# Query and key projection of layer 1 written out turned, with the rotation on turned heads

## The chip, the cores and the metric

The program runs on one core of a Trainium2 chip. The metric is device microseconds of one execution. TensorE is called PE here (its weight loads PEld), VectorE DVE, ScalarE ACT, GpSimd POOL and SyncE SP.

## The reference

One step of a two-layer backbone over 512 sample tokens and 128 prompt tokens, width 2048. Layer 0 is a gated MLP beside grouped attention, layer 1 is differential attention. The part that matters is layer 1, for the sample tokens:

```python
z = h @ w_in                                   # 2048 x 8192: q, k, v, g
q = q.reshape(b_, t, C_HEADS, 2, C_QK_DIM)     # 16 heads, two maps of 64
k = k.reshape(b_, t, C_HEADS, 2, C_QK_DIM)
qr = rope_2d(q, row, col)
k_all = jnp.concatenate([rope_2d(k, row, col), ctx_k], axis=1)
s = jnp.einsum('bqhmd,bshmd->bhmqs', qb, k).astype(F32) * scale
p = jax.nn.softmax(s, axis=-1)
w = (p[:, :, 0] - lam * p[:, :, 1]).astype(v.dtype)
o = rms_norm(einsum('bhqs,bshe->bqhe', w, v), sub_g) * (1 - LAMBDA_INIT_1)
```

`rope_2d` turns pairs of elements that lie 16 apart inside each half of 32 of a map. Prompt tokens are not rotated.

## The kernel before

Every product is made of three: each float32 operand is split in a high and a low part (`x_hi` by ACT, `x_lo` by DVE), and hi*hi, hi*lo and lo*hi are added up in PSUM. The weights stream by in chunks of 512 columns. For a chunk, `project_tile` goes over 16 row tiles `kt`, and for each over 5 token tiles `t` (4 of the sample, 1 of the prompt). Such a step is a **slot**: three 128x512 matmuls at L645 with 128 tokens of `hT` held as the weights and 512 columns of `w_hi` or `w_lo` moving. A chunk has 80 slots and ends in five PSUM banks as tokens x columns. ACT copies them to `stage` (L970), POOL stores them to `z1` in DRAM.

Layer 1 has 16 such chunks: q, k and v of four heads each, in four groups, and four of the gate g. The attention of a head is woven into the slots of later chunks: `ORDER1` lists its steps, `AT1` the slot of each. Groups 0 to 2 (heads 0 to 11) take 60 slots a head, three chunks for four heads; heads 12 to 15 take one gate chunk each, their slots stretched by 6/5. Each of PE, ACT and DVE walks through the same list in its own program order: PE by slots, ACT and DVE by `kt`, behind the split of the weight tile two ahead (`w_hi` L952, `w_lo` L1370).

The steps are T (PE turns blocks, ACT takes the high part at L862 or L864, DVE the low part at L1246 or L1248), S (scores of one map and 128 queries: PE L540, DVE the maximum L1255, ACT exp L878), P (products with v), B (the output turned back, DVE L1294). S0 is the first S, S8 the ninth. In a head the first three T turn four query blocks (T0), four key blocks (T1), and the prompt's query, the cached key and the prompt's key (T2). ACT writes q twice, so T0 is four copies of 64x512, T1 two, T2 four of 64x128 and two of 64x256; DVE has two, two and four. T0 goes to one PSUM bank, T1 and T2 to those of the scores.

`t_ready` is PE's signal to ACT, `t_hi` ACT's to DVE, `t_free` DVE's back to PE. S0 waits until `t_free` of T2.

Between its own steps DVE calls `next(before)`: one piece of the norm of the head before (`norm_out`), at each step except some. The pieces are three empty ones, a start with three small operations, three rounds of three small operations (the last with L1223, a 128x640 product) and L1226, another, behind which `o_done` lets POOL store that head.

POOL loads q, k and the cached key of head h+1 as soon as PE has done T2 of head h, waits for the first products of head h, and rotates (`rotate_head`, L1817 to L1824): four operations each for q and k, then `roped`.

Of the kernel before, what the change touches and what calls it, by code (L numbers as in the profile page):

```python
# [82 lines left out]
AT0T = [0, 2, 4, 7, 11, 15, 18, 20, 23, 25, 28, 30, 32, 34, 39, 41, 43, 46, 48, 49, 52, 54, 58, 61, 63, 67, 70]  # L83
AT1 = [0, 1, 2, 9, 13, 17, 21, 25, 29, 30, 32, 34, 36, 38, 40, 41, 43, 44, 46, 49, 51, 53, 55, 56, 58, 59]

# [9 lines left out]
class Layer:  # L95


    def __init__(self, n, heads, maps, order):
        self.order = order
        self.n, self.heads, self.maps = n, heads, maps  # L100
        self.dk = P // maps
        self.scale = self.dk ** -0.5
        self.n_scores = maps * TT
        self.n_turn = 10
        self.n_bank = 13

# [7 lines left out]
def kernel_program(nc, a, outs):  # L114
# [4 lines left out]
    with ctx:  # L119
# [382 lines left out]
        def attention_pe(pe, L, h, order=None, tiles=(), fresh=True):  # L502
# [12 lines left out]
            def turn(q, blocks):  # L515

                bank = turn_bank(q)
                if bank == TURN:
                    bank_free(q)
                else:  # L520
                    pe.wait_ge(s.s_exp, h * NS + 1)
                if q == (3 if tiles else 2) and L.n == 0:
                    pe.wait_ge(mod_free, 9 if isinstance(h, int) and h == 7 else h + 3)
                for n, src in enumerate(blocks):
                    last = nc.tensor.transpose(ps[:, bank, n * P:(n + 1) * P], src, ident)  # L525
                last.then_inc(s.t_ready, 1 if fresh or q != 1 else 2)

# [30 lines left out]

            r = n = p = b = q = 0
            for kind in order or L.order:  # L560
                if kind == "T":
                    if r == 0:
                        pe.wait_ge(s.roped, h + 1)
                        blocks = [q_in[:, t, :] for t in range(TS)]
# [24 lines left out]
                elif kind == "S":  # L589
                    if n == 0:  # L590
                        pe.wait_ge(s.t_free, h * NF + 4)
                    if n < TS * L.maps:
# [29 lines left out]
        def _(pe):  # L622
# [12 lines left out]

            def project_tile(c, n, kt, step=None, F=None):

# [3 lines left out]
                for t in range(TT):  # L641
                    if kt == 0:
                        pe.wait_ge(acc_free, n * 5 + (t + 1))
                    for i, (x, w) in enumerate(((hT_hi, w_hi), (hT_hi, w_lo), (hT_lo, w_hi))):
                        last = nc.tensor.matmul(ps[:, t, :], x[:, kt, t * P:(t + 1) * P], w[:, kt % RING, :],  # L645
                                                start=(kt == 0 and i == 0), stop=(kt == KT - 1 and i == 2))
                    if kt == KT - 1:
                        last.then_inc(acc_ready, 1)
                    elif t == TT - 1:
                        last.then_inc(w_used, 1)  # L650
                    if step is not None:
                        step(kt * TT + t)
# [20 lines left out]

            def project_chunk(c, n, step=None, F=None, by_tiles=False):

# [6 lines left out]
                for kt in range(BY_TILES if by_tiles else KT):  # L682
                    if F is not None and kt + FEED < KT:
                        feed_turn(F, kt + FEED)
                        if kt == 0:
                            run_idle(3)
                    project_tile(c, n, kt, step, F)
                if by_tiles:
# [133 lines left out]

            project_chunk(C_L1, 15, F=2)
            with pe.Fori(1, 3) as i:
                project_chunk(i + C_L1, i + 15)
            for g in range(3):
                steps = chain([attention_pe(pe, L1, g * 4 + x) for x in range(4)])
                for n in range(3):
                    project_chunk(g * 3 + (C_L1 + 3 + n), g * 3 + (18 + n), stepper(steps, pace1, n))
                finish(steps)  # L830
# [20 lines left out]
        def attention_act(act, L, h, order=None, last_head=False, fresh=True, next_fresh=False):  # L851
# [3 lines left out]
            def turn(r, pieces):  # L855

                act.wait_ge(s.t_ready, h * NT + (r + 1))
                for (c0, c1), dst, *rows in pieces:
# [48 lines left out]
            else:  # L907
# [5 lines left out]
                      + w_pieces + w_pieces + [[((0, P), wT[0][:, 0, 0:P])]])  # L913
            r = n = p = 0
            for kind in order or L.order:
# [319 lines left out]
        def attention_dve(dve, L, h, order=None, tiles=(), last_head=False, before=None, fresh=True, next_fresh=False):  # L1235
# [3 lines left out]
            def turn(r, pieces):  # L1239

                dve.wait_ge(s.t_hi, h * NT + (r + 1))
                for (c0, c1), hi, lo, *rows in pieces:
# [72 lines left out]
            spatial_norms = [norm_spatial(dve, x, tile) for x, tile in enumerate(tiles)]  # L1315
            r = n = p = b = u = 0
            normed = spatial = 0
# [449 lines left out]
        def _(pool):  # L1767
# [5 lines left out]
            def z_at(l, i):  # L1773
                return z_d[l][i] if isinstance(i, int) else z_d[l][bass.ds(i, 1)].squeeze(0)

            def load_qk(L, h):

                s = S[L.n]
                if L.n == 0:
                    q = z_at(0, h // KV_HEADS + 1)[:, :, bass.ds((h % KV_HEADS) * P, P)]  # L1780
                    pool.dma_start(q_in[:, :, :], q).then_inc(s.qk_in, 16)
                    return
                q, k = (z_at(1, h // 4 * 3 + n)[:, :, bass.ds((h % 4) * P, P)] for n in range(2))
                ck = a["cache_k1"][0].rearrange("t h m d -> t (h m d)")[:, bass.ds(h * P, P)]
# [21 lines left out]
            def rotate_head(L, h, with_keys=True):  # L1806
# [287 lines left out]
def shape_constants():  # L2094
# [10 lines left out]
    for l, dk in enumerate((128, 64)):  # L2105
# [51 lines left out]
```

## Time and profile before

| | us |
|---|---|
| median of 3 runs (lowest, highest) | 2500.37 (2499.3, 2503.16) |
| the profiled execution | 2499.64 |
| its span | 2498.1 |
| PE busy | 2400.8 (96%) |
| DVE busy | 1603.1 (64%) |
| ACT busy | 895.1 (36%) |
| POOL busy | 357.8 (14%) |
| PE's share of the chain that ended last | 67% |
| DVE's and ACT's share of it | 15%, 7% |

Busy time of PE counts pipelined matmuls from issue to end, so neighbours overlap and a mean duration (405 ns at L645) is longer than the distance between two starts. Distances between starts are what adds up to time. The mean granted TensorE clock is 0.993.

### The profile page before, as it was taken

The page shows a single profiled execution, that of the slowest core. Times are in us where ns is not written, and L with a number is a line of the kernel's source. Part 1 is how long each engine was busy: PE and PEld are TensorE (multiplying, and loading weights), DVE is VectorE, ACT ScalarE, POOL GpSimd, SP SyncE. Part 2 cuts the span into 40 slices and gives each one's busy share as a digit, 9 for nine tenths or more (in the row PEclk, how much of TensorE's full clock was granted, in tenths as well). Part 3 has the DMA queues.
Part 4 walks back from the last instruction along what each step waited for, and adds up shares of the span by engine and source line. Part 5 has one row for each costly group of instructions (what it writes and reads, how often), then busy time and mean ns, then how long its engine had stood idle before and what let it go on. Part 6 is the DMA issues. An engine that isn't in the chain of part 4 may idle for free.

```text
span 2498.1 us, 35853 instructions
## 1 busy us (share of the span) xinstructions
PE 2400.8 (96%) x11782; PEld 1947.5 (78%) x11782; DVE 1603.1 (64%) x2908; ACT 895.1 (36%) x2020; POOL 357.8 (14%) x411
## 2 busy tenths in 40 slices
PE   5999999999999999999999999999999999999996
PEld 2588888888888778878877787778777888877885
DVE  5457776788785467666355666666666666564876
ACT  3222333332332222222244454444444444432223
POOL 0002011121110110000122212222222212101000
PEclk8999999999999999999999999999999999999998
DMA  9955445555443766534332323333233333347666
GB/s 364 353 183 169 151 150 162 166 180 171 141 148 131 252 207 205 205 127 156 117 105 85 114 89 95 101 104 108 77 100 98 110 103 101 106 154 236 202 198 227
DMA packets 164439, 390.39 MB, mean 156 GB/s; under 512 B 14576, under 2 KB 15216, under 8 KB 159312
## 3 DMA queue, kind: packets, MB, share of 16 engines
q1 hardware_dynamic: 135680, 259.57, 32.3%
q0 software_dynamic: 28624, 129.12, 15.2%
q8 instruction: 72, 1.18, 0.2%
q14 instruction: 63, 0.52, 0.1%
HBM read 328.21 MB, written 62.78 MB: 157 GB/s over the span
## 4 chain that ended last, share of the span: by engine, by line
PE 67%; DVE 15%; ACT 7%; DVEq 5%; issue 4%; DMA 1%; SPq 1%; ACTq 0%; POOL 0%; POOLq 0%
PE ps L645 53%; PE ps L549 4%; DVE w_lo L1370 3%; DVE small L1255 3%; PE ps L540 3%; PE ps L525 2%; ACT w_hi L952 1%; DVE ada_sum L1400 1%; DVE work L1270 1%; DVEq L1470 1%; PE ps L661 1%; DVEq L1253 1%; PE ps L632 1%; PE ps L715 1%; ACT q_low_hi L864 1%
## 5 line engine op out<-in xcount | busy, mean ns | idle before, releaser
L645 PE MATMUL ps<-w_hi,hT_hi 128*128 128x512 f32 x2760 | 1118.9, 405 | 5.6 <-DVE hT_lo L1475 3.3
L645 PE MATMUL ps<-w_hi,hT_lo 128*128 128x512 f32 x2760 | 1080.2, 391 | 0.0
L645 PE MATMUL ps<-w_lo,hT_hi 128*128 128x512 f32 x2760 | 1078.1, 391 | 0.0
L645 PEld LDWEIGHTS ps<-w_hi,hT_lo 128*128 128x128 f32 x2760 | 518.1, 188 | 114.0
L645 PEld LDWEIGHTS ps<-w_hi,hT_hi 128*128 128x128 f32 x2760 | 519.9, 188 | 109.5 <-DVE hT_lo L1475 9.5
L1370 DVE TENSOR_TENSOR w_lo<-w_raw,w_hi 128x512 fp32r<-128x512 f32 x544 | 394.8, 727 | 313.7 <-ACT w_hi L952 306.8
L645 PEld LDWEIGHTS ps<-w_lo,hT_hi 128*128 128x128 f32 x2760 | 520.2, 188 | 86.8 <-issue 1.4
L952 ACT CAST w_hi<-w_raw 128x512 fp32r<-128x512 f32 x544 | 335.3, 619 | 438.2 <-PE ps L645 432.7
L1400 DVE SCALAR_TENSOR_TENSOR ada_sum<-w_raw,cond,ada_sum 128x512 f32<-128x512 f32 x480 | 357.4, 786 | 31.5 <-issue 7.9
L1255 DVE TENSOR_REDUCE small<-ps 128x1 f32<-128x640 f32 (+1 forms) x200 | 143.7, 718 | 62.1 <-PE ps L540 47.3
L878 ACT ACTIVATE work<-ps,small 128x640 f32<-128x640 f32 (+1 forms) x120 | 85.3, 711 | 248.5 <-DVE small L1255 248.5
L1246 DVE TENSOR_TENSOR wT_lo<-ps,wT_hi 128x512 fp32r<-128x512 f32 (+2 forms) x168 | 93.4, 556 | 105.7 <-ACT wT_hi L862 103.8
L862 ACT CAST wT_hi<-ps 128x512 fp32r<-128x512 f32 (+2 forms) x168 | 80.5, 479 | 212.0 <-PE ps L525 211.6
L525 PEld LDWEIGHTS ps<-consts,work 128*128 128x128 f32 x732 | 89.5, 141 | 52.6 <-DVE wT_lo L1246 15.6
L525 PE MATMUL ps<-consts,work 128*128 128x128 f32 x732 | 121.0, 276 | 5.5 <-DVE work L1294 3.0
L1817 POOL TENSOR_TENSOR rope_a<-work,tables 128x512 f32<-128x512 f32 x42 | 58.5, 1393 | 332.8 <-DVE work L1294 165.1
L878 ACT ACTIVATE third<-ps,small 128x640 f32<-128x640 f32 x64 | 51.0, 796 | 144.1 <-DVE small L1255 144.1
L1851 POOL DMA_DIRECT2D z<-stage x27 | 15.8, 584 | 464.4 <-ACTq L973 360.7
L540 PE MATMUL ps<-kT_hi,qT_hi 128*128 128x320 f32 (+1 forms) x216 | 66.7, 314 | 14.9 <-ACT third L878 9.6
L549 PE MATMUL ps<-wT_hi,v_hi 128*128 128x256 f32 (+1 forms) x264 | 73.9, 280 | 2.2 <-DVE wT_lo L1246 2.0
L549 PE MATMUL ps<-wT_hi,v_lo 128*128 128x256 f32 (+1 forms) x264 | 74.5, 282 | 0.0
L549 PE MATMUL ps<-wT_lo,v_hi 128*128 128x256 f32 (+1 forms) x264 | 74.4, 282 | 0.0
(201 smaller groups left out, 2232.8 us busy)
## 6 DMA issues: line engine op xcount, KB each, us to landing
w_raw<-in_w_in_dram SPq DMA_DIRECT2D x208, 512.0 KB, 3.9
w_raw<-in_w_ada_dram SPq DMA_DIRECT2D x256, 256.0 KB, 2.9
z<-stage POOLq DMA_DIRECT2D x27, 1280.0 KB, 5.1
w_raw<-in_w_out_dram SPq DMA_DIRECT2D x64, 512.0 KB, 4.4
work<-z POOLq DMA_DIRECT2D x60, 320.0 KB, 3.9
work<-in_w_ada_dram SPq DMA_DIRECT2D x24, 512.0 KB, 11.6
w_raw<-in_w_ada_dram SPq DMA_DIRECT2D x24, 512.0 KB, 11.5
work<-o POOLq DMA_DIRECT2D x8, 1280.0 KB, 7.1
```

Source lines behind the costliest of these rows:

```text
L525: last = nc.tensor.transpose(ps[:, bank, n * P:(n + 1) * P], src, ident)
L540: last = nc.tensor.matmul(ps[:, SC + b, 0:w], x[:, q0:q0 + P], y[:, k0:k0 + w], start=(i == 0), stop=(i == len(passes) - 1))
L549: last = nc.tensor.matmul(ps[:, TURN, 0:width], vv[x][:, vt, :], wT[y][:, k, 0:width], start=(k == 0 and i == 0), stop=(k == len(tiles) - ...
L645: last = nc.tensor.matmul(ps[:, t, :], x[:, kt, t * P:(t + 1) * P], w[:, kt % RING, :], start=(kt == 0 and i == 0), stop=(kt == KT - 1 and ...
L862: last = nc.scalar.copy(dst, src)
L878: nc.scalar.activation(dst if src.ndim == 2 else dst.rearrange("p (b w) -> p b w", b=2), src, ACT.Exp, bias=small[:, 20 + m:21 + m], accum ...
L952: nc.scalar.copy(w_hi[:, kt % RING, :], w_from(c, kt)).then_inc(w_hi_ready, 1)
L1246: last_op = nc.vector.tensor_tensor(lo, src, hi, ALU.subtract)
L1255: nc.vector.tensor_reduce(small[:, 20 + m:21 + m], src, AX_X if src.ndim == 2 else mybir.AxisListType.XY, ALU.max, negate=True).then_inc(s ...
L1370: nc.vector.tensor_tensor(w_lo[:, kt % RING, :], w_from(c, kt), w_hi[:, kt % RING, :].bitcast(F32), ALU.subtract).then_inc(w_lo_ready, 1)
L1400: last = nc.vector.scalar_tensor_tensor(ada_sum[:, k, :], w, c, ada_sum[:, k, :], ALU.mult, ALU.add)
L1817: nc.gpsimd.tensor_tensor(rope_a[:, :], flat, rope_c[:, :], ALU.mult)
```

## The change

Of each of the eight q and k chunks of layer 1, the first four slots of a row tile hold 128 columns of the weights and move all 512 sample tokens, so that the four banks end as four turned heads, 128 elements x 512 tokens. The prompt's slot stays as it was. `z1` keeps that layout. A DMA from DRAM to DRAM (`swap_halves`) makes a copy `z_swapped` in which each 16 rows have changed places with their neighbours. POOL loads q and k of a head and both swapped copies, and the rotation multiplies them by turned tables and adds. T0 and T1 fall away: ACT and DVE split q and k from SBUF. `next_qk` waits for `t_free` in place of `t_ready`. Core of the diff:

```diff
-ORDER1 = ["T", "T", "T", "S", "S", "S", "S", "S", "S", "T", "S", "T", "S", "T", "S", "P", "S", "B", "T", "T",
+ORDER1 = ["T", "S", "S", "S", "S", "S", "S", "T", "S", "T", "S", "T", "S", "P", "S", "B", "T", "T",
...
-AT1 = [0, 1, 2, 9, 13, 17, 21, 25, 29, 30, 32, 34, 36, 38, 40, 41, 43, 44, 46, 49, 51, 53, 55, 56, 58, 59]
+AT1 = [0, 9, 13, 17, 21, 25, 29, 30, 32, 34, 36, 38, 40, 41, 43, 44, 46, 49, 51, 53, 55, 56, 58, 59]
...
+        self.skip = 0 if maps == 1 else 2
+        self.n_turn = 10 - self.skip
+        self.n_bank = 13 - self.skip
...
+        q_flat = work[:, 0:NTOK]
+        k_flat = work[:, NTOK:2 * NTOK]
...
+        zs_d = dram("z_swapped", (8, P, TS * NC))
...
-                bank = turn_bank(q)
+                bank = turn_bank(q + L.skip)
...
-            r = n = p = b = q = 0
+            r = L.skip
+            n = p = b = q = 0
             for kind in order or L.order:
                 if kind == "T":
+                    if r == L.skip:
+                        pe.wait_ge(s.roped, h + 1)
...
-                        pe.wait_ge(s.t_free, h * NF + 4)
+                        pe.wait_ge(s.t_free, h * NF + 4 - L.skip)
...
-                        last = nc.tensor.matmul(ps[:, t, :], x[:, kt, t * P:(t + 1) * P], w[:, kt % RING, :],
+                        if turned_out and t < TS:
+                            held, moving = w[:, kt % RING, t * P:(t + 1) * P], x[:, kt, 0:TS * P]
+                        else:
+                            held, moving = x[:, kt, t * P:(t + 1) * P], w[:, kt % RING, :]
+                        last = nc.tensor.matmul(ps[:, t, :], held, moving,
...
-            project_chunk(C_L1, 15, F=2)
-            with pe.Fori(1, 3) as i:
-                project_chunk(i + C_L1, i + 15)
+            project_chunk(C_L1, 15, F=2, turned_out=True)
+            project_chunk(C_L1 + 1, 16, turned_out=True)
+            project_chunk(C_L1 + 2, 17)
...
-                    project_chunk(g * 3 + (C_L1 + 3 + n), g * 3 + (18 + n), stepper(steps, pace1, n))
+                    project_chunk(g * 3 + (C_L1 + 3 + n), g * 3 + (18 + n), stepper(steps, pace1, n), turned_out=n < 2)
...
-                act.wait_ge(s.t_ready, h * NT + (r + 1))
+                if L.n == 1 and r == L.skip:
+                    act.wait_ge(s.roped, h + 1)
+                    for src, moves in sample_pieces:
+                        for dst, m, to, scale in moves:
+                            x = src[64 * m:64 * m + 64, 0:TS * P]
+                            dst = dst[64 * to:64 * to + 64, 0:TS * P]
+                            if scale == 1.0:
+                                nc.scalar.copy(dst, x)
+                            else:
+                                nc.scalar.activation(dst, x, ACT.Copy, scale=scale)
+                act.wait_ge(s.t_ready, h * NT + (r + 1 - L.skip))
...
+            sample_pieces = [(q_flat, [((qT, q_low)[m][0], m, to, L.scale) for m in range(2) for to in (m, 1 - m)]),
+                             (k_flat, [(kT[m], m, m, 1.0) for m in range(2)])]
...
-                dve.wait_ge(s.t_hi, h * NT + (r + 1))
+                dve.wait_ge(s.t_hi, h * NT + (r + 1 - L.skip))
+                if L.n == 1 and r == L.skip:
+                    for m, z in enumerate((qT, q_low)):
+                        rows = slice(64 * m, 64 * m + 64)
+                        nc.vector.scalar_tensor_tensor(z[1][rows, 0:TS * P], q_flat[rows, 0:TS * P], L.scale,
+                                                       z[0][rows, 0:TS * P].bitcast(F32), ALU.mult, ALU.subtract)
+                    for m in range(2):
+                        nc.vector.tensor_tensor(kT[m][64 - 64 * m:128 - 64 * m, 0:TS * P], k_flat[64 * m:64 * m + 64, 0:TS * P],
+                                                kT[m][64 * m:64 * m + 64, 0:TS * P].bitcast(F32), ALU.subtract)
...
+            def zs_at(g, n):
+                i = g * 2 + n
+                return zs_d[i] if isinstance(i, int) else zs_d[bass.ds(i, 1)].squeeze(0)
+            def swap_halves(g, n):
+                src = z_at(1, g * 3 + n)[:, 0:TS, :].rearrange("(x s j) t n -> s x j (t n)", s=2, j=16)
+                dst = zs_at(g, n).rearrange("(x s j) n -> s x j n", s=2, j=16)
+                for k in range(2):
+                    pool.dma_start(dst[1 - k], src[k]).then_inc(z_swapped, 16)
...
-                q, k = (z_at(1, h // 4 * 3 + n)[:, :, bass.ds((h % 4) * P, P)] for n in range(2))
                 ck = a["cache_k1"][0].rearrange("t h m d -> t (h m d)")[:, bass.ds(h * P, P)]
-                for dst, src in ((q_in[:, :, :], q), (k_in[:, :, :], k), (ck_in[:, :], ck)):
-                    pool.dma_start(dst, src).then_inc(s.qk_in, 16)
+                pool.dma_start(ck_in[:, :], ck).then_inc(s.qk_in, 16)
+                for n, (flat, swapped) in enumerate(((q_flat, rope_a), (k_flat, rope_b))):
+                    z = z_at(1, h // 4 * 3 + n)
+                    turned = z[:, 0:TS, :].rearrange("p t n -> p (t n)")[:, bass.ds((h % 4) * NC, NC)]
+                    pool.dma_start(flat[:, 0:TS * P], turned).then_inc(s.qk_in, 16)
+                    pool.dma_start(flat[:, TS * P:NTOK], z[:, TS, bass.ds((h % 4) * P, P)]).then_inc(s.qk_in, 16)
+                    pool.dma_start(swapped[:, :], zs_at(h // 4, n)[:, bass.ds((h % 4) * NC, NC)]).then_inc(s.qk_in, 16)
...
-                    wait(s.qk_in, h * 48 + 48)
+                    wait(s.qk_in, h * 112 + 112)
+                    for flat, swapped in ((q_flat, rope_a), (k_flat, rope_b)):
+                        z = flat[:, 0:TS * P]
+                        nc.gpsimd.tensor_tensor(z, z, rope_c[:, :], ALU.mult)
+                        nc.gpsimd.tensor_tensor(swapped[:, :], swapped[:, :], rope_s[:, :], ALU.mult)
+                        pool.drain()
+                        nc.gpsimd.tensor_tensor(z, z, swapped[:, :], ALU.add)
+                    pool.drain().then_inc(s.roped, 1)
+                    return
...
-                wait(S[L.n].t_ready, h * L.n_turn + (3 - L.n_turn))
+                if L.n == 0:
+                    wait(S[0].t_ready, h * L.n_turn + (3 - L.n_turn))
+                else:
+                    wait(S[1].t_free, h * L.n_bank + (2 - L.n_bank))
...
+                swap_halves(0, n)
+            wait(z_swapped, 64)
...
+                    if x == 3:
+                        wait(z_swapped, g * 64 + 128)
...
+                    if 0 < x < 3:
+                        swap_halves(g + 1, x - 1)
...
-            rope[l, n] = tab.reshape(TS, P, P).transpose(1, 0, 2).reshape(P, TS * P)
+            rope[l, n] = tab.reshape(TS, P, P).transpose(1, 0, 2).reshape(P, TS * P) if l == 0 else tab.T
```

PE at the start of a head in group 0 to 2 of layer 1, before (L525 are the transposes T0, T1, T2, `work` holds `q_in` and `k_in`):

```order
L525 MATMUL ps<-consts,work 128x128 x4
L645 MATMUL ps<-w_hi,hT_hi 128x512
L645 MATMUL ps<-w_lo,hT_hi 128x512
L645 MATMUL ps<-w_hi,hT_lo 128x512
L525 MATMUL ps<-consts,work 128x128 x4
L645 MATMUL ps<-w_hi,hT_hi 128x512
L645 MATMUL ps<-w_lo,hT_hi 128x512
L645 MATMUL ps<-w_hi,hT_lo 128x512
L525 MATMUL ps<-consts,work 128x128 x3
```

And now (L530 is T2, L656 a projection matmul):

```order
L530 MATMUL ps<-consts,work 128x128 x3
L656 MATMUL ps<-hT_hi,w_hi 128x512
L656 MATMUL ps<-hT_hi,w_lo 128x512
L656 MATMUL ps<-hT_lo,w_hi 128x512
```

T0 and T1 are gone, and T2 stands one slot behind the head's start in place of three.

ACT at the start of a head, before, from the split of a weight tile on:

```order
L952 CAST w_hi<-w_raw 128x512
L864 ACTIVATE qT_hi<-ps 64x512 x2
L864 ACTIVATE q_low_hi<-ps 64x512 x2
L862 CAST kT_hi<-ps 64x512
L862 CAST kT_lo<-ps 64x512
L864 ACTIVATE qT_hi<-ps 64x128 x2
L864 ACTIVATE q_low_hi<-ps 64x128 x2
```

And now, where `work` at L877 and L875 is the rotated head in SBUF:

```order
L976 CAST w_hi<-w_raw 128x512
L877 ACTIVATE qT_hi<-work 64x512 x2
L877 ACTIVATE q_low_hi<-work 64x512 x2
L875 CAST kT_hi<-work 64x512
L875 CAST kT_lo<-work 64x512
L885 ACTIVATE qT_hi<-ps 64x128 x2
L885 ACTIVATE q_low_hi<-ps 64x128 x2
```

The copies are the same in number and order; the first six read SBUF.

DVE in the middle of a head, before (L1223 and L1226 are the two products of `norm_out`, L1255 the maxima of S6 and S7):

```order
L1143 SCALAR_TENSOR_TENSOR small<-small 128x5
L1223 TENSOR_TENSOR work<-work,small 128x640
L1370 TENSOR_TENSOR w_lo<-w_raw,w_hi 128x512
L1246 TENSOR_TENSOR wT_lo<-ps,wT_hi 128x512
L1255 TENSOR_REDUCE small<-ps 128x1
L1265 RECIPROCAL ssq<-ssq 128x2
L1267 SCALAR_TENSOR_TENSOR small<-ssq,small 128x1
L1270 SCALAR_TENSOR_TENSOR work<-third,small,work 128x640
L1226 TENSOR_TENSOR work<-work,gsub 128x640
L1246 TENSOR_TENSOR wT_lo<-ps,wT_hi 128x512
L1370 TENSOR_TENSOR w_lo<-w_raw,w_hi 128x512
L1255 TENSOR_REDUCE small<-ps 128x1
```

And now at the same rows (L1247 and L1250 are those products, L1287 a maximum):

```order
L1302 SCALAR_TENSOR_TENSOR work<-third,small,work 128x640
L1163 TENSOR_TENSOR small<-small 128x5
L1165 SCALAR_TENSOR_TENSOR small<-small 128x5
L1167 SCALAR_TENSOR_TENSOR small<-small 128x5
L1278 TENSOR_TENSOR wT_lo<-ps,wT_hi 128x512
L1163 TENSOR_TENSOR small<-small 128x5
L1165 SCALAR_TENSOR_TENSOR small<-small 128x5
L1167 SCALAR_TENSOR_TENSOR small<-small 128x5
L1247 TENSOR_TENSOR work<-work,small 128x640
L1403 TENSOR_TENSOR w_lo<-w_raw,w_hi 128x512
L1287 TENSOR_REDUCE small<-ps 128x1
L1250 TENSOR_TENSOR work<-work,gsub 128x640
```

Both products moved down: the first now stands between the split of T's weights (L1278) and the maximum of S7, the second behind that maximum.

## Rows read from the trace of the kernel before

**Rows 1.** Heads 8 to 11: PE, PEld, DVE, ACT, POOL busy us, clock, DMA share.
```profile
1722.00:1952.00 230.00, 224.50 (x1147) 183.05 (x1147) 143.38 (x293) 111.93 (x280) 53.17 (x59) 1.00 0.32 98
```

**Rows 2.** Waits of PE, whole span: us in total, times, longest.
```profile
PE ps L540 <- ACT third L878: 9.6, 15, 0.8
```

**Rows 3.** PE in time, start of head 5: start, us, engine, line, operation, idle before.
```profile
1549.93 0.63 PE L525 MATMUL ps<-consts,work 128*128 128x128 f32 x4
...
1552.23 0.49 PE L525 MATMUL ps<-consts,work 128*128 128x128 f32 x3
...
1552.80 0.39 PE L645 MATMUL ps<-w_lo,hT_hi 128*128 128x512 f32 x1
...
1553.95 0.39 PE L645 MATMUL ps<-w_hi,hT_hi 128*128 128x512 f32 x1
...
1557.67 0.41 PE L540 MATMUL ps<-kT_hi,qT_hi 128*128 128x320 f32 x1 [0.15 <-DVE kT_lo L1246]
```

**Rows 4.** ACT in time, start of head 5.
```profile
1548.57 0.27 ACT L938 COPY oT<-ps 128x128 f32<-128x128 f32 x1 [1.41 <-PE ps L549]
1548.73 0.62 ACT L952 CAST w_hi<-w_raw 128x512 fp32r<-128x512 f32 x1
1550.60 1.20 ACT L864 ACTIVATE qT_hi<-ps 64x512 fp32r<-64x512 f32 x2 [1.24 <-PE ps L525]
...
1554.23 0.55 ACT L864 ACTIVATE qT_hi<-ps 64x128 fp32r<-64x128 f32 x2
...
1555.75 0.37 ACT L862 CAST kT_lo<-ps 64x256 fp32r<-64x256 f32 x1
```

**Rows 5.** DVE in time, start of head 5.
```profile
1553.04 0.68 DVE L1248 SCALAR_TENSOR_TENSOR qT_lo<-ps,qT_hi 64x512 fp32r<-64x512 f32 x1 [2.65 <-ACT q_low_hi L864]
...
1556.15 0.28 DVE L1248 SCALAR_TENSOR_TENSOR qT_lo<-ps,qT_hi 64x128 fp32r<-64x128 f32 x1 [0.30 <-ACT kT_lo L862]
...
1557.18 0.43 DVE L1246 TENSOR_TENSOR kT_lo<-ps,kT_lo 64x256 fp32r<-64x256 f32 x1
```

**Rows 6.** ACT in time, start of head 4, at the start of a chunk.
```profile
1493.07 0.62 ACT L952 CAST w_hi<-w_raw 128x512 fp32r<-128x512 f32 x1 [0.16 <-issue]
1493.62 1.20 ACT L864 ACTIVATE qT_hi<-ps 64x512 fp32r<-64x512 f32 x2
```

**Rows 7.** PE in time, S0 of head 4.
```profile
1500.69 0.42 PE L540 MATMUL ps<-kT_hi,qT_hi 128*128 128x320 f32 x1 [0.15 <-DVE kT_lo L1246]
```

**Rows 8.** ACT in time, start of head 14, under a gate chunk.
```profile
2090.21 1.19 ACT L864 ACTIVATE qT_hi<-ps 64x512 fp32r<-64x512 f32 x2
```

**Rows 9.** PE in time, S0 of head 14.
```profile
2097.65 0.30 PE L540 MATMUL ps<-kT_hi,qT_hi 128*128 128x320 f32 x1
```

**Rows 10.** DVE in time, middle of head 4.
```profile
1519.37 0.17 DVE L1139 TENSOR_TENSOR small<-small 128x5 f32<-128x5 f32 x1
...
1520.08 0.82 DVE L1223 TENSOR_TENSOR work<-work,small 128x640 f32<-128x640 f32 x1
1520.82 0.69 DVE L1370 TENSOR_TENSOR w_lo<-w_raw,w_hi 128x512 fp32r<-128x512 f32 x1
...
1527.32 0.82 DVE L1255 TENSOR_REDUCE small<-ps 128x1 f32<-128x640 f32 x1
```

**Rows 11.** PE in time, S8 of head 4.
```profile
1529.18 0.33 PE L540 MATMUL ps<-kT_hi,qT_hi 128*128 128x128 f32 x1 [0.66 <-ACT third L878]
```

**Rows 12.** POOL in time, rotation for head 6.
```profile
1590.38 1.35 POOL L1817 TENSOR_TENSOR rope_a<-work,tables 128x512 f32<-128x512 f32 x1 [5.00 <-PE ps L549]
...
1598.03 1.29 POOL L1824 TENSOR_TENSOR work<-rope_a,work 128x512 f32<-128x512 f32 x1
```

**Rows 13.** PE in time, start of head 6.
```profile
1608.19 0.63 PE L525 MATMUL ps<-consts,work 128*128 128x128 f32 x4
```

**Rows 14.** Groups of instructions by form, layer 1: line, operation, count, busy us, mean ns.
```profile
L952 ACT CAST w_hi<-w_raw 128x512 fp32r<-128x512 f32 x208 | 127.4, 616 | 2.0 <-issue 2.0
...
L862 ACT CAST wT_hi<-ps 128x512 fp32r<-128x512 f32 x64 | 37.5, 586 | 53.0 <-PE ps L525 53.0
```

More of the change, by code:

```diff
@@ L103, in __init__ @@
         self.n_scores = maps * TT
-        self.n_turn = 10
-        self.n_bank = 13
+        self.skip = 0 if maps == 1 else 2
+        self.n_turn = 10 - self.skip
+        self.n_bank = 13 - self.skip
 def chain(parts):
@@ L298, in kernel_program @@
         copied = sem("copied")
+        z_swapped = sem("z_swapped")
         q_cleared = sem("q_cleared")
@@ L525, in turn @@
                     last = nc.tensor.transpose(ps[:, bank, n * P:(n + 1) * P], src, ident)
-                last.then_inc(s.t_ready, 1 if fresh or q != 1 else 2)
+                last.then_inc(s.t_ready, 1 if fresh or q != 1 or L.n == 1 else 2)
             def scores(n, q0, halves):
@@ L557, in back @@
                 last.then_inc(s.b_ready, 1)
-            r = n = p = b = q = 0
+            r = L.skip
+            n = p = b = q = 0
             for kind in order or L.order:
                 if kind == "T":
+                    if r == L.skip:
+                        pe.wait_ge(s.roped, h + 1)
                     if r == 0:
-                        pe.wait_ge(s.roped, h + 1)
                         blocks = [q_in[:, t, :] for t in range(TS)]
@@ L634, in feed_turn, with project_tile @@
                 last.then_inc(turn_ready, 1)
-            def project_tile(c, n, kt, step=None, F=None):
+            def project_tile(c, n, kt, step=None, F=None, turned_out=False):
                 if F is not None:
@@ L672, in run_idle, with project_chunk @@
                     nc.tensor.matmul(ps[:, MOD_ROWS[0], 0:256], ident, consts[:, 0:256], start=True, stop=True)
-            def project_chunk(c, n, step=None, F=None, by_tiles=False):
+            def project_chunk(c, n, step=None, F=None, by_tiles=False, turned_out=False):
                 if F is not None:
@@ L686, in project_chunk @@
                             run_idle(3)
-                    project_tile(c, n, kt, step, F)
+                    project_tile(c, n, kt, step, F, turned_out)
                 if by_tiles:
@@ L913, in attention_act @@
                       + w_pieces + w_pieces + [[((0, P), wT[0][:, 0, 0:P])]])
-            r = n = p = 0
+            sample_pieces = [(q_flat, [((qT, q_low)[m][0], m, to, L.scale) for m in range(2) for to in (m, 1 - m)]),
+                             (k_flat, [(kT[m], m, m, 1.0) for m in range(2)])]
+            r = L.skip
+            n = p = 0
             for kind in order or L.order:
@@ L1315, in attention_dve @@
             spatial_norms = [norm_spatial(dve, x, tile) for x, tile in enumerate(tiles)]
-            r = n = p = b = u = 0
+            r = L.skip
+            n = p = b = u = 0
             normed = spatial = 0
@@ L2084, in _ @@
             free_head(L1, 14)
-            wait(S[1].t_ready, 160)
+            wait(S[1].t_ready, 16 * L1.n_turn)
             load_g(1, 0)
```

## Prediction

> **What bounds the kernel now.** I read the stretches of layer 1 first. PE is busy 224.50 of 230 us there at a granted clock of 1.00, DVE 143.38, ACT 111.93 and POOL 53.17 [rows 1]. So each microsecond of PE's program order counts, and what PE waits for inside a head counts as much. The second view is PE's waits: before the score matmuls it waits 15 times on ACT's exp, 9.6 us in all [rows 2], most of them at S8 as in head 4 [rows 11], and S0 waits on DVE's key split [rows 3, 7]. These two places have no slack. The rest is read from the instructions in order of time around them. I count three kinds of heads: nine that start inside a chunk (1 to 3, 5 to 7, 9 to 11), three that start with one (0, 4, 8), and four under gate chunks (12 to 15).
>
> **PE: what goes.** T0 and T1 are 128 transposes in all. From T0 of head 5 at 1549.93 to T2 at 1552.23 are 2.30 us [rows 3]. The projection matmuls behind follow each other at (1553.95 - 1552.80) / 5 = 0.23 us [rows 3], so the six between T0 and T2 cost 1.38 us. That leaves 0.92 us a head, or 14.7 us in 16 heads.
>
> The mean of one transpose in the profile is 0.276 us, and eight of these would be 2.2 us a head; but they overlap, and only starts add up. The Trainium skill, "TensorE: Matmul & The Clock Gate", section "Part 4: PE-mode transpose", gives about 275 ns for one inside a kernel. Counted as a price that would make 35 us, and by the rows it is 14.7 us, so the trace does not bear it out as a cost in a row of transposes.
>
> The projection matmuls only exchange the held and the moving operand, both 128x128 held and 512 moving as before. I cost that at nothing.
>
> **What PE then waits for: S0.** S0 needs the splits of q and k by ACT and DVE. Before, ACT copies T0, then T1, then T2, signals after each, and DVE follows one step behind: in head 5 ACT starts at 1550.60 and ends with 1555.75 + 0.37 = 1556.12 [rows 4], DVE starts at 1553.04, ends at 1557.18 + 0.43 = 1557.61 [rows 5], and S0 starts at 1557.67 behind it [rows 3]. Now there is one T. Its `t_hi` comes behind all twelve copies of ACT, and DVE's wait for `t_hi` stands ahead of all its eight operations. So the two engines no longer overlap, they add up. DVE's eight take 1557.61 - 1553.04 less 0.30 idle = 4.27 us [rows 5]. ACT's first six take 1554.23 - 1550.60 = 3.63 us and the last six 1.89 us [rows 4]. Read from SBUF, six may be faster: a weight split started 0.55 us before the next copy [rows 6], six of these are 3.3 us. Between 3.3 and 3.63 no row is nearer; I keep both ends and take the middle.
>
> The gain is that ACT need not wait for PE's T0. How much, depends on what holds it ahead. Inside a chunk its last work is the copy of the last product of the head before, released by PE at 1548.57, and one weight split, 1548.73 to 1549.35 [rows 4]. So it can start at 1549.3 in place of 1550.60. The new S0 of head 5 is 1549.28 + 3.3 + 1.89 + 4.27 + 0.06 = 1558.80, or 1549.35 + 3.63 + 1.89 + 4.27 + 0.06 = 1559.20: 1.13 to 1.53 us behind the old 1557.67, and I take 1.3. The 0.92 us of PE is inside these differences, since both are counted from the same slot. At a chunk's start ACT came from the evacuation and did not wait for T0, so nothing is won: 1493.62 [rows 6] + 9.52 to 9.85 is 1503.14 to 1503.47 against 1500.69 [rows 7], 2.45 to 2.78 later, I take 2.6. Under a gate chunk 2090.21 [rows 8] + 9.52 to 9.85 against 2097.65 [rows 9]: 2.1 to 2.4, I take 2.25. Sum: 9 x 1.3 + 3 x 2.6 + 4 x 2.25 = 28.5 us, with ends of 26 and 32.
>
> In the rows of layer 1 a 128x512 cast takes ACT 616 ns from SBUF and 586 ns from PSUM [rows 14], while DVE's split of a weight tile takes 0.69 us from SBUF [rows 10] and that of q 0.68 us from PSUM [rows 5]. The Trainium skill, "VectorE: DVE Perf Modes", section "The TRN2 errata — SBUF-src ops pay a fixed extra latency per instruction", charges ScalarE 52 cycles more for an SBUF source and VectorE 62 cycles fewer. As an estimate by that page six copies lose 0.26 us and DVE's four win 0.26 us: nothing in sum. By the rows only the loss is seen, 0.03 us a copy, 0.2 us a head, 3 us in all. It is inside the range.
>
> **What PE then waits for: S8.** `norm_out` advances by one piece a step. Two steps fewer stand ahead, and of the next steps S2 and S3 are excepted, so every piece comes later: its three empty ones now fall on T, S0 and S1, the third round with the 128x640 product goes from S5 to the T behind S6, and the last product from S6 to S7. At the old place the second is done before the maximum of S7 at 1527.32. S8 at 1529.18 waits 0.66 us for the exp behind that maximum [rows 10, 11]. Now there stand, between S6 and that maximum, two rounds (the second and the third; one is 1520.08 - 1519.37 = 0.71 us) and the product (1520.82 - 1520.08 = 0.74 us) [rows 10], 2.16 us, and L1226 with its drain, about 0.9 us, has gone. The maximum of S7 comes 1.2 us later, and so do its exp and S8. What was taken from S0 to S5 doesn't help, since DVE's wait for weights ahead of S6 ends with ACT. Twelve heads have it: 14.4 us. In the gate heads S8 is natural, six slots more lie between; I take nothing there. Bounds: 0, if the DVE time freed at S5 pulls all forward, and 1.4 x 12 = 17 us.
>
> **What is hidden.** POOL's rotation has six operations of 128x512 instead of four of that and four halves, about the same 9 us: for head 6 it runs from 1590.38 to 1598.03 + 1.29 = 1599.32 [rows 12], and that head begins at 1608.19 [rows 13]. It has 8.9 us of slack. The loads of a head (seven DMAs in place of three) are issued some 6 us later than now, behind DVE, and have until the rotation, 30 us on. The eight swaps of 1 MB follow the stores of q and k, ahead of the fourth head's `next_qk`; behind them on POOL are that load and a store of a head that is not ready for 25 us. `o_done` comes some 4 us later with L1226, and so does the store of the head, whose landing DVE waits for at B0. POOL, which waits for that landing too, went on to rotate 5.00 us behind the store's issue, and not by it but by PE [rows 12], and B0 is later still. So this slack gets thin but may hold: 0 to 0.5 us in twelve heads.
>
> **Sum.** 2499.64 (this execution) + 28.5 + 14.4 = 2542.5 us. This execution lies 0.73 us below the median of 2500.37, so against the median it would be 2543; the small gains that I left at nothing (T waits on PE, S0 and S1 lighter on DVE) make me say 2542.
>
> **Rivals.**
> A: PE's saving shows. If ACT got to a head's copies 2.5 us earlier than I say, or the two engines split faster, S0 would be ready at its slot and PE, busy 97% of these stretches, would only lose work: 2500.4 - 14.7 = 2485.7. For it speaks that PE bounds the stage. Against it: ACT waited 1.41 us for PE's last product [rows 4], it can't be further ahead; and DVE must come behind ACT. It decides from the point where ACT's twelve copies end 2.5 us earlier. 8%.
> B: only S0 is late. The DVE time freed at S5 brings S6 and S7 forward, and `norm_out` costs nothing: 2500.4 + 28.5 = 2529. Likely enough, since DVE has idle time elsewhere. 22%.
> C: both, and `o_free` or a swap late as well: a store 1 us too late stops DVE at B0, which holds back the next T. 1 to 1.5 us in 12 heads more: 2554 to 2560. The slack is thin. 10%.
> D: costs and gains cancel within 0.2%, which is about what a measurement of this kernel can tell from no change: it needs half of A and half of B. 4%.
> The forecast itself: 56%.
>
> **Numbers.** The range takes in the ends of the first term (-2.5, +3.5), the second at 0, and part of C. It is 2518 to 2556, its lower end under B by the 11 us by which both engines could be quicker from SBUF. Faster is A, 8%; same 4%; slower 88%.
>
> **What would show it.** Right: PE's wait before S0 on DVE's k split, over 2 us in each head, and DVE's first q split starting right behind ACT's last k copy. PE's wait at S8 near 2 us in twelve heads. The time outside layer 1 unchanged. POOL's rotation ends well ahead of each head. The spacing of projection matmuls as before. Wrong: DVE starts its q split while ACT is still copying, S0 without a wait, or a spacing of matmuls in q and k chunks other than 0.23 us.

## The result and the profile after

The changed kernel takes 2579.82 us (median of 5 runs, 2575.22 to 2582.76), the kernel before beside it 2499.90 (2499.3 to 2503.16): 1.0315 times as long, 95% interval 1.0302 to 1.0328. The forecast of 2542 us, range to 2556, was wrong: the sign held, the loss was 80 us where 42 had been forecast.

The profiled execution took 2575.22 us, 75.6 more than the one of before. It is the fastest of the five, so 4 us of the 80 between the medians are in no trace. Heads 8 to 11, from the T of head 8 to that of head 12 (columns as in [rows 1]):

```profile
1765.30:2015.30 250.00, 228.13 (x1114) 187.72 (x1113) 143.70 (x292) 112.15 (x280) 61.07 (x71) 0.96 0.33 107
```

From T0 of head 8 to T0 of head 12 were 229.8 us before. In these stretches (250.0 us long, before 230.0) PE's busy time is up by 3.6 us although work was taken from it, PE idles 21.9 us instead of 5.5, and the granted clock is 0.96 where [rows 1] have 1.00. The last is something for which the prediction had no term. PE's waits over the whole span (us in total, times, longest), beside [rows 2]:

```profile
PE ps L545 <- DVE kT_lo L1278: 50.1, 16, 4.4
PE ps L545 <- ACT third L899: 25.2, 15, 2.1
```

**S0.** PE in time from the T of head 5, then ACT and DVE; they answer to [rows 3], [rows 4] and [rows 5]:

```profile
1574.68 0.49 PE L530 MATMUL ps<-consts,work 128*128 128x128 f32 x3
...
1580.94 0.39 PE L656 MATMUL ps<-w_hi,hT_lo 128*128 128x512 f32 x1
1584.06 0.61 PE L545 MATMUL ps<-kT_hi,qT_hi 128*128 128x320 f32 x1 [2.74 <-DVE kT_lo L1278]
...
1585.27 0.63 PE L656 MATMUL ps<-hT_hi,w_hi 128*128 128x512 f32 x1
1585.70 0.63 PE L656 MATMUL ps<-hT_hi,w_lo 128*128 128x512 f32 x1
...
1587.70 0.39 PE L656 MATMUL ps<-hT_hi,w_hi 128*128 128x512 f32 x1
1587.93 0.39 PE L656 MATMUL ps<-hT_hi,w_lo 128*128 128x512 f32 x1
```
```profile
1573.49 0.62 ACT L976 CAST w_hi<-w_raw 128x512 fp32r<-128x512 f32 x1
1574.01 1.27 ACT L877 ACTIVATE qT_hi<-work 64x512 fp32r<-64x512 f32 x2
...
1577.84 0.55 ACT L885 ACTIVATE qT_hi<-ps 64x128 fp32r<-64x128 f32 x2
...
1579.35 0.37 ACT L883 CAST kT_lo<-ps 64x256 fp32r<-64x256 f32 x1
```
```profile
1579.75 0.68 DVE L1269 SCALAR_TENSOR_TENSOR qT_lo<-work,qT_hi 64x512 fp32r<-64x512 f32 x1 [4.61 <-ACT kT_lo L883]
...
1583.58 0.43 DVE L1278 TENSOR_TENSOR kT_lo<-ps,kT_lo 64x256 fp32r<-64x256 f32 x1
```

ACT starts ahead of PE's T and ends 5.04 us behind it; only 0.03 us later does DVE begin, and PE waits 2.74 us. S0 stands 9.38 us behind the T; before, it stood 7.74 behind T0. The delay does not end there: from 1585.27 on, PE's matmuls start 0.43 us apart, and from 1587.70 on 0.23 apart. The same 17 or so instructions from S0 to S1 took 3.44 us before. Three heads (3, 5 and 7), from S0 to S1, last columns clock, DMA share, GB/s:

```profile
1458.92:1462.36 3.44, 3.44 (x17) 2.95 (x17) 1.76 (x3) 1.39 (x3) 2.87 (x6) 1.00 0.43 89
1584.06:1589.08 5.02, 5.02 (x16) 4.26 (x17) 2.19 (x3) 1.39 (x3) 3.80 (x7) 0.66 0.59 185
1711.04:1717.32 6.28, 6.28 (x16) 5.19 (x17) 2.18 (x3) 1.39 (x3) 3.86 (x7) 0.51 0.67 206
```

All three come behind the same wait of 2.73 or 2.74 us. In head 3 PE stays at its upper level (2.4 GHz, granted 1.00), in head 5 it is at the lower one (1.2 GHz, 0.50) for about two thirds of the stretch (mean 0.66), in head 7 for nearly all of it (0.51). Such a fall costs 1.4 to 1.6 us, or 2.8. Ten of the twelve heads 0 to 11 show one here.

**S8.** DVE in time in the middle of head 4, and PE at its S8; before: [rows 10] and [rows 11].

```profile
1548.83 0.83 DVE L1247 TENSOR_TENSOR work<-work,small 128x640 f32<-128x640 f32 x1
1549.58 0.68 DVE L1403 TENSOR_TENSOR w_lo<-w_raw,w_hi 128x512 fp32r<-128x512 f32 x1
1550.35 0.82 DVE L1287 TENSOR_REDUCE small<-ps 128x1 f32<-128x640 f32 x1
1551.27 0.83 DVE L1250 TENSOR_TENSOR work<-work,gsub 128x640 f32<-128x640 f32 x1
```
```profile
1552.21 0.33 PE L545 MATMUL ps<-kT_hi,qT_hi 128*128 128x128 f32 x1 [1.75 <-ACT third L899]
...
1554.36 0.41 PE L554 MATMUL ps<-wT_hi,v_hi 128*128 128x256 f32 x1
1554.58 0.42 PE L554 MATMUL ps<-wT_lo,v_hi 128*128 128x256 f32 x1
```

The last product of `norm_out` (now L1250) is behind the maximum of S7 and the third round with L1247 ahead of it, as forecast; S8 waits 1.75 us where it waited 0.66. Here too the products behind the wait are at the lower clock, 0.22 us apart. In a gate head the shift was costed at nothing, and S8 is indeed on time (S7 to S8 is 4.25 us in both kernels), but it costs 0.7 us one step later, at P0. Head 14, DVE and then PE:

```profile
2130.15 0.69 DVE L1403 TENSOR_TENSOR w_lo<-w_raw,w_hi 128x512 fp32r<-128x512 f32 x1 [0.54 <-ACT w_hi L976]
2130.76 0.42 DVE L1278 TENSOR_TENSOR wT_lo<-ps,wT_hi 128x256 fp32r<-128x256 f32 x1
```
```profile
2131.23 0.39 PE L554 MATMUL ps<-wT_hi,v_hi 128*128 128x256 f32 x1 [0.38 <-DVE wT_lo L1278]
2131.45 0.28 PE L554 MATMUL ps<-wT_lo,v_hi 128*128 128x256 f32 x1
```

P0 waits for DVE's `wT_lo`, and that stands behind a weight split which waits for ACT. ACT is late because its exp of S7 starts at 2128.72 (before: 2127.39, against an S8 that is only 0.15 us earlier), and that exp is late because the maximum of S7 stands behind the product L1247. The product L1250, over at 2129.61, holds nothing up here.

**POOL** in time, store of head 4 and rotation for head 6; before: [rows 12].

```profile
1616.76 0.87 POOL L1901 DMA_DIRECT2D o<-work  x1 [14.67 <-DVEq L1252]
1620.73 1.29 POOL L1863 TENSOR_TENSOR work<-work,tables 128x512 f32<-128x512 f32 x1 [3.10 <-DMA o<-work]
...
1628.19 1.56 POOL L1866 TENSOR_TENSOR work<-work 128x512 f32<-128x512 f32 x1
```

The rotation ends at 1629.75, ahead of head 6's T at 1636.91. It waits now for the landing of a store that comes later, but no step of PE comes later for it.

**Where the time is.** Each interval from one S to the next, as the start of its first matmul, summed over the 16 heads, less the same sum of before; us of one profiled execution each. Sums are good to 0.1 us. Intervals without a column differ by under 0.3, with one exception (e6_best) that is named.

| kernel | median | S9 to next S0 | S0 to S1 | S2 to S4 | S7 to S8 | S8 to S9 |
|---|---|---|---|---|---|---|
| after | 2579.8 | +30.1 | +19.5 | -3.0 | +15.0 | +11.1 |
| e1_split | 2510.7 | -11.0 | +0.1 | -0.2 | +15.4 | +6.1 |
| e2_pace | 2556.6 | +31.5 | +23.1 | -2.9 | -0.1 | 0.0 |
| e3_both | 2491.6 | -10.1 | +0.3 | 0.0 | +0.1 | 0.0 |
| e4_fill | 2562.2 | +31.0 | +0.2 | -3.0 | +15.1 | +17.1 |
| e5_merge | 2561.4 | +40.3 | +22.9 | -3.0 | -0.2 | 0.0 |
| e6_best | 2486.6 | -10.2 | +0.3 | 0.0 | -9.7 | -1.1 |
| e7_late | 2525.7 | -0.7 | -0.1 | -0.4 | +15.2 | +8.8 |
| e8_fill_e2 | 2533.1 | +33.9 | -0.6 | -2.9 | -0.2 | 0.0 |

For the changed kernel the row and the 3.0 us by which head 0's S0 is later behind its own T make 75.7, and the two profiled executions are 75.6 apart. What lies outside these steps comes to less than 1 us in sum.

### The profile page after: what moved, and what is told of

It is laid out like the page before. It is cut to its first block, busy times and chain, and to the rows that moved or that the text cites. A ratio compares the mean times of both kernels' runs of the same rounds, so it can differ in the third digit from the quotient of the medians.

```text
span 2573.7 us, 35750 instructions
## 1 busy us (share of the span) xinstructions
PE 2412.7 (94%) x11654; PEld 1959.7 (76%) x11654; DVE 1603.9 (62%) x2908; ACT 896.9 (35%) x2020; POOL 385.1 (15%) x459
## 4 chain that ended last, share of the span: by engine, by line
PE 67%; DVE 15%; ACT 7%; DVEq 5%; issue 4%; DMA 2%; SPq 0%; ACTq 0%; POOL 0%; POOLq 0%
PE ps L656 53%; PE ps L554 4%; PE ps L545 4%; DVE w_lo L1403 2%; DVE small L1287 2%; PE ps L530 2%; ACT w_hi L976 1%; DVEq L1285 1%; DVE ada_sum L1433 1%; PE ps L672 1%; PE ps L639 1%; DVEq L1503 1%; DVE work L1302 1%; ACT q_low_hi L877 1%; PE ps L726 1%
## 5 line engine op out<-in xcount | busy, mean ns | idle before, releaser
L656 PE MATMUL ps<-w_hi,hT_hi 128*128 128x512 f32 x2248 | 910.5, 405 | 5.4 <-DVE hT_lo L1508 3.3
L656 PE MATMUL ps<-w_hi,hT_lo 128*128 128x512 f32 x2248 | 881.5, 392 | 0.0
L656 PE MATMUL ps<-w_lo,hT_hi 128*128 128x512 f32 x2248 | 880.0, 391 | 0.0
L656 PEld LDWEIGHTS ps<-w_hi,hT_hi 128*128 128x128 f32 x2248 | 424.9, 189 | 95.4 <-DVE hT_lo L1508 9.4
L656 PEld LDWEIGHTS ps<-w_hi,hT_lo 128*128 128x128 f32 x2248 | 423.4, 188 | 92.6
L656 PEld LDWEIGHTS ps<-w_lo,hT_hi 128*128 128x128 f32 x2248 | 425.0, 189 | 73.8 <-issue 1.4
L656 PE MATMUL ps<-hT_hi,w_hi 128*128 128x512 f32 x512 | 213.9, 418 | 0.0
L656 PE MATMUL ps<-hT_hi,w_lo 128*128 128x512 f32 x512 | 205.3, 401 | 0.0
L656 PE MATMUL ps<-hT_lo,w_hi 128*128 128x512 f32 x512 | 204.5, 399 | 0.0
L1287 DVE TENSOR_REDUCE small<-ps 128x1 f32<-128x640 f32 (+1 forms) x200 | 143.6, 718 | 94.9 <-PE ps L545 82.7
L1278 DVE TENSOR_TENSOR wT_lo<-ps,wT_hi 128x512 fp32r<-128x512 f32 (+2 forms) x168 | 93.2, 555 | 92.0 <-ACT wT_hi L883 91.4
L656 PEld LDWEIGHTS ps<-hT_lo,w_hi 128*128 128x128 f32 x512 | 99.3, 194 | 22.7
L656 PEld LDWEIGHTS ps<-hT_hi,w_hi 128*128 128x128 f32 x512 | 100.0, 195 | 16.1
L656 PEld LDWEIGHTS ps<-hT_hi,w_lo 128*128 128x128 f32 x512 | 100.0, 195 | 15.4
```

The source lines that it names most:

```text
L656: last = nc.tensor.matmul(ps[:, t, :], held, moving, start=(kt == 0 and i == 0), stop=(kt == KT - 1 and i == 2))
L1278: last_op = nc.vector.tensor_tensor(lo, src, hi, ALU.subtract)
L1287: nc.vector.tensor_reduce(small[:, 20 + m:21 + m], src, AX_X if src.ndim == 2 else mybir.AxisListType.XY, ALU.max, negate=True).then_inc(s ...
```

## The experiments

**Signals of their own for q and k**

```diff
+                        last.then_inc(s.flat_hi, 1)      # ACT, behind the q copies and behind the k copies
...
-                dve.wait_ge(s.t_hi, h * NT + (r + 1 - L.skip))
                 if L.n == 1 and r == L.skip:
+                    dve.wait_ge(s.flat_hi, h * 2 + 1)    # ahead of the two q splits
...
+                    dve.wait_ge(s.flat_hi, h * 2 + 2)    # ahead of the two k splits
...
+                dve.wait_ge(s.t_hi, h * NT + (r + 1 - L.skip))
```

> The changed kernel, but ACT signals after its four copies of q and again after its two of k, and DVE takes each low part behind its own signal, so the two engines overlap again at a head's start. Theory 1 (S0 is late because ACT and DVE add up, and behind each wait of some 3 us the granted clock falls to its lower level for a while): S0 comes at most 1.2 us earlier than in the kernel before in the nine heads inside a chunk, the same in the rest, no low clock behind S0; the delay at S8 stays (15 us, and some 8 us behind it). 2512 us, 2503 to 2522. Theory 2 (the extra time is in the copies from SBUF, or in turned projection matmuls, and the order of signals matters little): over 2550 us.

Measured 2510.67 us (ratio 1.0043, 1.0026 to 1.0060). DVE and PE at the start of head 5:

```profile
1556.59 0.68 DVE L1271 SCALAR_TENSOR_TENSOR qT_lo<-work,qT_hi 64x512 fp32r<-64x512 f32 x1 [1.46 <-ACT q_low_hi L878]
...
1560.80 0.43 DVE L1282 TENSOR_TENSOR kT_lo<-ps,kT_lo 64x256 fp32r<-64x256 f32 x1
```
```profile
1561.29 0.42 PE L546 MATMUL ps<-kT_hi,qT_hi 128*128 128x320 f32 x1
```

DVE starts behind ACT's q copies, and S0 has no wait. Two signals bring back 69 us: S0's lateness and the long S0 to S1 are gone, S8 to S9 is 5.0 us shorter since fewer heads fall to the lower clock there (3 in place of 6), and PE's saving shows at last, 10 to 11 us of it.

**Three pieces of `norm_out` behind the single T**

```diff
-                    next(before, None)
+                    for _ in range(3 if kind == "T" and r == 3 else 1):
+                        next(before, None)
```

> The changed kernel, but DVE takes three pieces of norm_out behind the single T of a head, so that every later piece stands where it stood before the change. Theory 1: the intervals S7 to S8 and S8 to S9 go back to those of the kernel before (15 and 11 us in all), S0 and the low clock behind it stay: 2553 us, 2547 to 2560. Theory 2 (S8 is late because of S0 or of the clock, not of norm_out): 2575 us or more.

Measured 2556.59 us (1.0219, 1.0202 to 1.0236). S7 to S8 and S8 to S9 are those of before. This profiled execution reached head 0's T 4.2 us later than the one of before did, where the edit changes nothing.

**Both**

> Both edits: own signals for q and k, and the pieces of norm_out at their old places. Theory 1: nothing is left but the saved transposes, of which the heads inside a chunk show 1.1 us each: 2489 us, 2484 to 2494, granted clock as in the kernel before. Theory 2 (swap DMAs, more loads, copies from SBUF or turned matmuls cost something of their own): 2500 us or more.

Measured 2491.64 us (0.9963, 0.9949 to 0.9977), faster than before by 8.5 us, 0.4%, which is small but clear of the noise. So the turned projections, the swapped copies with their DMAs and the rotation on them cost nothing that shows; all of the loss came from the signals and the pace.

**Twelve more matmuls ahead of S0** (into a bank of PSUM, their result is not used)

```diff
+                        if L.n == 1:
+                            pe.wait_ge(s.t_free, h * NF + 1)
+                            for _ in range(12):
+                                nc.tensor.matmul(ps[:, TURN, :], hT_hi[:, 0, 0:P], hT_hi[:, 0, 0:NC], start=True, stop=True)
                         pe.wait_ge(s.t_free, h * NF + 4 - L.skip)
```

> The changed kernel, with 12 projection-shaped matmuls of a head's own ahead of S0's wait, into a free bank, whose result nobody reads: they fill about 2.7 us of PE's wait there. Theory 1: S0 comes at the same time as in the changed kernel, S0 to S1 goes back from about 4.9 to 3.4 us in the heads inside a chunk, granted clock 1.00 there: 2561 us, 2555 to 2568. Theory 2 (S1 is late because ACT and DVE lag behind a late S0, and the low clock is only what the records say): S0 to S1 stays at 4.9 us, 2580 us or more.

Measured 2562.19 us (1.0243, 1.0226 to 1.0260). Work was added and the kernel got 17.6 us faster: S0 is as late as in the changed kernel, and S0 to S1 is 3.41 us again. At S8, which is not filled, ten heads fall to the lower clock in place of six (+17.1 in place of +11.1); why more of them do is not shown.

**The same fill, 14 matmuls, with `norm_out` in its place**

> The changed kernel with three pieces of norm_out behind T, so that S8 is where it was before, and with 14 more matmuls of 512 columns ahead of S0 in each head, whose result is not used: they fill PE's wait for DVE's split of k and make nothing ready sooner. Theory (the waits at S0 lower the granted clock, which costs some 23 us between S0 and S1): S0 comes as late as without them, S0 to S1 goes back to 3.4 us (4.1 in the gate heads), 2534 us (2530 to 2540). Rival (the interval S0 to S1 is long for another reason, such as DVE or the order of products): 2556 us or more.

Measured 2533.10 us (1.0132, 1.0117 to 1.0148), 23.5 under its partner without the fill (e2_pace). Fourteen are a little more than the wait holds: S0 comes 2.4 us later in sum than in the partner. Head 6 of the partner, PE in time and S0 to S1:

```profile
1640.30 0.42 PE L545 MATMUL ps<-kT_hi,qT_hi 128*128 128x320 f32 x1 [2.74 <-DVE kT_lo L1278]
```
```profile
1640.30:1645.32 5.02, 5.02 (x16) 4.14 (x17) 2.81 (x6) 1.39 (x3) 3.85 (x7) 0.66 0.60 181
```

And the same head with the fill (L601):

```profile
1627.26 3.34 PE L601 MATMUL ps<-hT_hi 128*128 128x512 f32 x14
1630.43 0.30 PE L545 MATMUL ps<-kT_hi,qT_hi 128*128 128x320 f32 x1
```
```profile
1630.43:1633.76 3.33, 3.33 (x17) 2.83 (x16) 2.00 (x6) 1.40 (x3) 2.63 (x5) 1.00 0.42 110
```

With PE kept busy for the 3.1 us ahead of S0, the clock stays at 1.00 and the stretch takes 3.33 us in place of 5.02. The fall of the clock behind PE's wait at S0 is thereby shown as a price of its own. In the partner it is 23.1 us, on top of the 34.5 by which the S0 themselves come later (31.5, and 3.0 in head 0).

**The kernel before with DVE's splits in a row**

```diff
+                if L.n == 1 and r < 2:
+                    held.extend((r, piece) for piece in pieces)
+                    return
...
+                if L.n == 1 and r == 2:
+                    for b, ((c0, c1), hi, lo, r0, r1, to, scale) in held:
...
-                last_op.then_inc(s.t_free, 1 if fresh or r != 1 else 2)
+                last_op.then_inc(s.t_free, 3 if L.n == 1 and r == 2 else 1 if fresh or r != 1 else 2)
```

> The kernel before, with its three transposed products T0, T1, T2 and its projection products as they are; only DVE's four low parts of q (T0) and the two of k (T1) are put behind ACT's last signal, ahead of the two behind T2, so that DVE does its eight operations in a row. Theory (the splits no longer overlap, and the wait at S0 lowers the granted clock): S0 comes 2.7 us later in 12 heads and 2.4 us in 4, some 42 us, and the low clock from S0 to S1 costs some 20 us more: 2560 us (2550 to 2568). The lateness is then caused without any turned projection. Rival 1 (the clock's fall belongs to the new order of products, not to the wait): 2543 us, S0 to S1 stays at 3.4 us. Rival 2 (S0's lateness came from the SBUF source or the DMA traffic of the swap): no more than 2505 us.

Measured 2561.44 us (1.0241, 1.0226 to 1.0257). PE at S0 of head 5 and its next projections:

```profile
1585.98 0.42 PE L540 MATMUL ps<-kT_hi,qT_hi 128*128 128x320 f32 x1 [2.94 <-DVE kT_lo L1258]
...
1586.82 0.63 PE L645 MATMUL ps<-w_hi,hT_hi 128*128 128x512 f32 x1
1587.24 0.63 PE L645 MATMUL ps<-w_lo,hT_hi 128*128 128x512 f32 x1
```

No turned projection is in this program, and it has the late S0 and the low clock all the same. Both belong to the merged signal.

**The kernel before with a late `norm_out`**

```diff
-            for _ in range(3):
+            for _ in range(5):
                 yield
```

> The kernel before with two more empty pieces at the head of norm_out, and nothing else: its rounds and products stand as late against S0 to S7 as in the changed kernel, while T0, T1, T2 and the projections are as they were. Theory (the shift alone makes S8 late): S7 to S8 15 us longer in sum, S8 to S9 6 to 11 us longer, 2521 us (2517 to 2527). Rival (the shift costs only where S0 is late as well): 2500 to 2503 us.

Measured 2525.68 us (1.0098, 1.0082 to 1.0114). PE at S8 of head 4, and the waits over the whole span:

```profile
1541.50 0.33 PE L540 MATMUL ps<-kT_hi,qT_hi 128*128 128x128 f32 x1 [1.77 <-ACT third L878]
```
```profile
PE ps L540 <- ACT third L878: 25.5, 15, 2.2
```

The shift costs the same 15 us at S8 without a late S0. Of the 8.8 us behind it 2.8 are P0's wait in the four gate heads, and four heads (0, 2, 6, 10) have 1.5 each at the lower clock. 3.7 us of the profiled execution's 26 lie ahead of head 0's T0, where nothing was edited; the profiled executions of e2_pace, e3_both and e5_merge are 3.0 to 4.2 us late there as well, so that part is not the edit's.

**A faster pace** (the third kernel above with one line more)

```diff
-                    for _ in range(3 if kind == "T" and r == 3 else 1):
+                    for _ in range(3 if kind == "T" and r == 3 else 2 if kind == "S" and n == 1 else 1):
```

> The changed kernel with both repairs (a signal of its own behind ACT's q copies and behind its k copies, and three pieces of norm_out behind the single T), and a second piece of norm_out at S0, so that the round and product that stood at S6 come a step earlier and leave the maximum of S7 free. Theory (DVE's work ahead of the maximum of S7 decides S8): the interval S7 to S8 gets 0.6 us shorter in 12 heads, 2485 us (2481 to 2490). Rival (DVE's work put at S4 and S5 delays their maxima by as much): 2491 to 2496 us, with the gain of S7 to S8 lost at S4 to S6.

Measured 2486.59 us (0.9952, 0.9938 to 0.9965). Both theories had a part: S7 to S8 and S8 to S9 get 10.8 us shorter, and S5 to S6 and S6 to S7 get 6.4 and 1.0 longer, since DVE's first product stands ahead of the maximum of S5 now and the second ahead of that of S6. PE's waits for the exp, whole span:

```profile
PE ps L546 <- ACT third L901: 6.9, 15, 0.8
```

By the intervals it is 3.5 us better than the kernel without the line; the two intervals of the ratios overlap, so that by itself is not settled. Both are faster than the kernel before, by 0.4 and 0.5%.

## Why the prediction was wrong

**The step that failed is the price of a wait.** The prediction added up how much later S0 and S8 come and took PE's work between the waits to last as long as before. Behind waits of 1.7 to 4.4 us PE ran at 1.2 GHz for part of the next stretch. That is the 19.5 us from S0 to S1, and of the 11.1 us from S8 to S9 the 8.3 that are not P0's wait: 28 of the 76 us. What is left is 48 us, and with that the time would have lain inside the range. The fills (23.5 and 17.6 us back for work added) and the kernel before with the merged signal (22.9 us there) show it for S0; for S8 it is read from the clock in the trace and no fill was tried. The prediction itself named waits of over 2 us at S0 as a sign of being right. All rows that it had read stood at a clock of 1.00 with waits under 1 us [rows 1, 2], so none had the price of a long wait, and it should have said so and bounded it. The Trainium skill, "TensorE: Matmul & The Clock Gate", section "HAM oscillation — how this bites in real kernels", describes a loop that waits for a DMA in every turn and starts every turn at the lower clock, and says the penalty comes again each time; its waits are longer than most of these. At S0 the trace agrees in 10 heads of 12 and not in heads 2 and 3, nor in the four gate heads. As an estimate, the 1.6 us of head 5 in all sixteen heads would have been 26 us on top.

**S0: mechanism right, size low.** Forecast 28.5 us, measured 30.1 + 3.0 = 33.1. DVE's eight took 4.26 us (forecast 4.27), ACT's first six 3.83 (1574.01 to 1577.84), outside the 3.3 to 3.63 that were kept as ends. By groups, ACT's copy of 64x512 from SBUF is 631 ns against 591 from PSUM for q, 621 against 582 for k; DVE's splits are the same from both, 683 to 694 ns. The bound of 3.3 came from how soon a copy follows a weight split, and does not hold for six in a row. So this term is 4.6 us too low, and ACT's copies are where it was mis-sized: they took longer than either end.

**S8: right**, 15.0 for 14.4. Missed was the gate heads' P0, four times 0.7. Missed too were 3.0 us that came back between S2 and S4: in head 6 the first matmul of S3 started 0.36 us behind the last projection before it, now 0.23. This goes with the late S0 and not with the moved `norm_out`: the kernel before with the merged signal has it (-3.0), e1_split, where `norm_out` is as late, does not (-0.2). Why is not shown.

**PE's saving: right as a count, half right as a use.** In e3_both the interval S9 to S0 is 1.06 us shorter on average ahead of the nine heads that start inside a chunk: the 0.92 of the transposes and the 0.15 that S0 had waited before. Ahead of heads 4 and 8, which start with a chunk, it is 0.2 us longer, and ahead of the gate heads 0.2 to 0.3 shorter. That makes 10 us where 14.7 had been counted: in these six heads and head 0 S0 still waits, 6.2 us in all.

**Hidden things** were hidden: rotation, loads, swaps, later stores, exchanged operands (the projections' spacing is 0.228 us in both kernels at full clock). Of the rivals none came in. A looked for the gain in an earlier end of ACT's copies or in faster splits; e1_split and e3_both show that an earlier start of DVE is enough. With that and the pace mended the kernel is 8.5 us faster, where A spoke of 14.7.

## What to carry to other kernels

When work is moved out of PE, look at what its stages had signalled: three turnings were also three signals, and one signal in their place made two engines add up that had overlapped. Give each consumer a signal behind the last thing it reads. And where a schedule counts steps, as `norm_out` does, a step taken away shifts all that is tied to the count. Price a wait of PE at its length and once more for the clock behind it. Here that second price was nothing behind waits of up to 1.6 us (S0 in e1_split and e3_both), and from nothing to 2.9 us behind those of 1.7 us and more, so it has to be a range.

## What was not expected of the hardware

- At S0 of the changed kernel the same wait of 2.72 to 2.74 us left the clock at 1.00 in heads 2 and 3, cost 1.4 to 1.6 us in five others and 2.8 in two. The three heads that start a chunk (0, 4, 8) waited 4.0 to 4.4 us and paid 1.5, 1.6 and 2.8. In the gate heads a wait of 3.3 us cost nothing (S0 to S1 4.11 us, 4.01 before), and the same wait cost 1.6 to 2.9 us in the kernel with the pace mended (e2_pace). What decides it isn't settled.
- Matmuls whose result nobody reads made a kernel faster by 23.5 us when they stood in a wait that PE had anyway.
- ACT pays 39 ns more for a 64x512 copy from SBUF than from PSUM; DVE pays nothing either way.
